# HGRN2 mixer of a hybrid decoder step: decay products from level to level in place of logs, scans and exponentials, in one stage

### Which function is being tuned?

```python
log_f = jnp.logaddexp(jnp.log(lbh), jnp.log1p(-lbh) + jax.nn.log_sigmoid(hd(f)))
S, o = hgrn2_scan(S0, jax.nn.silu(hd(q)), -jnp.expm1(log_f), hd(i), log_f)
o = rms(o) * gn * jax.nn.silu(hd(g))
return o.reshape(B, T, C).astype(u.dtype) @ w_o, S

def step(S, inp):                       # one chunk of tokens
    qc, kc, vc, gc = inp
    b = jnp.cumsum(gc, axis=2)
    o = jnp.einsum('bhtd,bhdv->bhtv', qc * jnp.exp(b), S)
    rel = b[:, :, :, None, :] - b[:, :, None, :, :]
    dec = jnp.where(tri, jnp.exp(jnp.where(tri, rel, 0.0)), 0.0)
    att = jnp.einsum('bhtd,bhtsd,bhsd->bhts', qc, dec, kc)
    o = o + jnp.einsum('bhts,bhsv->bhtv', att, vc)
    bl = b[:, :, -1:]
    S = jnp.exp(bl[:, :, 0])[..., None] * S + jnp.einsum('bhsd,bhsv->bhdv', kc * jnp.exp(bl - b), vc)
    return S, o
```

### Which lines change?

The seven phases become two. `b`, `QD`, `KD`, `t1`, `t2` go; `QA`, a `tree` of decay products over blocks of 2 to 128 tokens, and both halves of the sample state (`low`, `high`) come. SEGS are now three: chunk 0, chunk 1, sample.

- In the projection phase POOL multiplies QA = q*w for each head and then makes the tree, seven multiplications, each of neighbouring products of the level below. SP issues a read of 2 MB (`low`) after the 17th quarter.
- In the one phase that follows, a round's factors are those of the round before times one product of the tree: `lengthen` multiplies the later blocks of QA, `shrink` the earlier blocks of k, both in place, 512 numbers per partition and chunk. DVE does `lengthen` for chunk 0, POOL the rest. There are no logs, scans or exponentials in the rounds, and products and picks wait for each chunk apart.
- The transposes, and the sample's heads (`decode` on PE, `mask` on ACT in eight parts, `carry` on DVE in eight parts), stand between the rounds, as the table `decoded` says: head 0 in round 2, two heads each in rounds 3, 4 and 5, head 7 in round 6.
- `decode` writes its products to banks 5 and 6 alone, and waits for the `carry` of the head before (`grown`).
- Behind round 7 come the chunks' outputs and states, and the norm in five units of a bank each, one of them the sample; ACT's Ln and Exp now alternate three times in place of once. The store of the prompt's state S1 is the last DMA of the phase.

```diff
+                    if n == 16:
+                        sp.dma_start(low[:, :, :], dram["hgrn_s0"][0]).then_inc(ch.s0_loaded, 16)
...
+            @s["block"].gpsimd
+            def _(pool):
+                for t in range(KT):
+                    pool.wait_ge(s["shaped"], t + 1)
+                    pool.tensor_tensor(QA[:, t, :], q[:, t, :], w[:, t, :], ALU.mult).then_inc(s["grown"], 1)
+                for n, h in enumerate(sizes):
+                    below = spans(h // 2)[:, :, 0:2 * sizes[h]].rearrange("p k (m two) -> p k m two", two=2)
+                    pool.tensor_tensor(spans(h).unsqueeze(3), below[:, :, :, 0:1], below[:, :, :, 1:2], ALU.mult).then_inc(s["grown"], 1)
+                    pool.wait_ge(s["grown"], KT + n + 1)
...
+        decoded = {2: (0,), 3: (1, 2), 4: (3, 4), 5: (5, 6), 6: (7,)}
...
+                def products(r, seg):
+                    if r:
+                        pe.wait_ge(picked[seg], r)
+                    if r >= 2:
+                        pe.wait_ge(late[seg], r - 1)
+                        pe.wait_ge(early[seg], r - 1)
+                    T, per = SEGS[seg][1], HG if seg == 2 else 4
+                    qq = QA if r else q
+                    for h in range(HG):
+                        out = ch.bank[2 * seg + h // per][0:T, h % per * T:(h % per + 1) * T]
+                        mm = pe.matmul(out, k[:, h, tokens_of(seg)], qq[:, h, tokens_of(seg)], start=True, stop=True)
+                    mm.then_inc(prod[seg], 1)
...
+                def decode(h):
+                    pe.wait_ge(ch.s0_loaded, 16 * (h // 4 + 1))
+                    pe.matmul(ch.bank[4][:, h * NS:(h + 1) * NS], vtok[0:NS, 2, cols(h)], atts[:, h * NS:(h + 1) * NS], start=True, stop=False, skip_group_check=True)
+                    for b_ in range(DB):
+                        pe.matmul(ch.bank[4][:, h * NS + DT * b_:h * NS + DT * (b_ + 1)], S0(h)[:, b_ * P:(b_ + 1) * P],
+                                  QA[:, h, SEQ + DT * b_:SEQ + DT * (b_ + 1)], start=False, stop=(b_ == DB - 1), skip_group_check=True)
+                    pe.wait_ge(s["masked"], h + 1)
+                    if h:
+                        pe.wait_ge(s["grown"], h)
+                    for f in range(2):
+                        mm = pe.matmul(ch.bank[5 + f][:, :], ktok[0:NS, 2, cols(h)], vm[h % 2][:, 4 * f:4 * f + 4, :].rearrange("p b v -> p (b v)"), start=True, stop=True)
+                    mm.then_inc(s["u_done"], 1)
...
+                def lengthen(r, seg):
+                    h = 1 << (r - 1)
+                    first_, second = halves_of(QA, seg, h)
+                    by = span(h, seg).rearrange("p k (m two) -> p k m two", two=2)[:, :, :, 0:1].broadcast_to(tuple(second.shape))
+                    dve.wait_ge(prod[seg], r + 1)
+                    if r > 1:
+                        dve.wait_ge(late[seg], r - 1)
+                    dve.tensor_tensor(second, second, by, ALU.mult).then_inc(late[seg], 1)
+
+                def carry(h):
+                    dve.wait_ge(s["u_done"], h + 1)
+                    for b_ in range(DB):
+                        st = S0(h)[:, b_ * P:(b_ + 1) * P]
+                        ins = dve.scalar_tensor_tensor(st, st, ends[:, h, b_:b_ + 1], ch.bank[5 + b_ // 4][:, b_ % 4 * P:(b_ % 4 + 1) * P], ALU.mult, ALU.add)
+                    ins.then_inc(s["grown"], 1)
...
+                for r in range(ROUNDS):
+                    if r < 3:
+                        pick(r, 2)
+                    if r:
+                        lengthen(r, 0)
+                    pick(r, 0)
+                    pick(r, 1)
+                    for h in decoded.get(r, ()):
+                        carry(h)
...
+                mean(3)
+                mean(4)
+                close(1)
+                close(2)
+                dve.wait_ge(s["s2_done"], 1)
+                for h in range(HG):
+                    dve.scalar_tensor_tensor(S1[:, cols(h)], S1[:, cols(h)], span(CH, 1)[:, h, 0:1],
+                                             ch.bank[5 + 2 * (h // 4)][:, h % 4 * P:(h % 4 + 1) * P], ALU.mult, ALU.add).then_inc(s["s2_made"], 1)
+                close(3)
+                close(4)
...
+                for r in range(1, ROUNDS):
+                    if r < 3:
+                        shrink(r, 2)
+                        lengthen(r, 2)
+                    shrink(r, 0)
+                    shrink(r, 1)
+                    lengthen(r, 1)
```

More of the change, by code:

```diff
@@ L591, in _, with halves_of @@
                 dve.wait_ge(s["final"], KT)
-SEGS = [(0, CH), (CH, CH)] + [(SEQ + DT * b, DT) for b in range(DB)]
-def pairs(a, t0, n, half):
+SEGS = [(0, CH), (CH, CH), (SEQ, NS)]
+def halves_of(a, seg, half):
+    t0, n = SEGS[seg]
     v = a[:, :, t0:t0 + n].rearrange("p h (m two f) -> p h m two f", two=2, f=half)
-    return v[:, :, :, 1, :], v[:, :, :, 0, :], v[:, :, :, 0, half - 1:half]
-def groups(level):
-    return [(0, SEQ, 0)] + ([(SEQ, NS, SEQ // 2)] if 2 << level <= DT else [])
+    return v[:, :, :, 0, :], v[:, :, :, 1, :]
 def hgrn_mixer(ch, i):
@@ L621, in hgrn_mixer @@
         bank = lambda n: ch.bank[n % 7][:, 0:N]
-        with Phase(nc, "dve act_lb max_done done taken felt high_made split x_high x_low" + RMS) as s:
+        with Phase(nc, "dve act_lb max_done done taken felt shaped grown high_made split x_high x_low" + RMS) as s:
             @s["block"].sync
@@ L732, in _, with turned @@
             @s["block"].scalar
             def _(act):
[L734 to L741, removed]
+                def turned(n):
+                    src, seg, half = TURNS[n]
+                    T = SEGS[seg][1]
+                    act.wait_ge(s["turned"], n + 1)
+                    act.activation((vtok if src == "v" else ktok)[0:T, seg, half * 512:(half + 1) * 512], ch.bank[turn_bank[n]][0:T, :], ACT.Copy).then_inc(s["tok_copied"], 1)
@@ new lines, in _ @@
+                mask(0)
+                for n in range(2, 6):
+                    turned(n)
+                mask(1)
+                turned(6)
+                turned(7)
+                for h in range(2, HG):
+                    mask(h)
+                square(0)
+                turned(8)
+                turned(9)
+                square(1)
+                square(2)
+                turned(10)
+                root((0,))
+                square(3)
+                square(4)
+                turned(11)
@@ L743, in _ @@
+                root((1, 2))
+                root((3, 4))
+                act.wait_ge(s["rooted"], 5)
             @s["block"].vector
             def _(dve):
[L745 to L775, removed]
@@ L795, in _ @@
[L795 to L805, removed]
-                        pool.tensor_tensor(out, anchor.broadcast_to(tuple(early.shape)), early, ALU.subtract).then_inc(s["earlier"], 1)
@@ new lines, in lengthen @@
+                def lengthen(r, seg):
+                    h = 1 << (r - 1)
+                    first_, second = halves_of(QA, seg, h)
+                    by = span(h, seg).rearrange("p k (m two) -> p k m two", two=2)[:, :, :, 0:1].broadcast_to(tuple(second.shape))
+                    pool.wait_ge(prod[seg], r + 1)
+                    if r > 1:
+                        pool.wait_ge(late[seg], r - 1)
+                    pool.tensor_tensor(second, second, by, ALU.mult).then_inc(late[seg], 1)
```

416 lines of the change are left out of this document (187 added, 229 removed).

### What does the profiler show before the change?

One profiled execution on the slowest core, in us unless ns is written; L12 is line 12 of the kernel. 1 busy time (PEld: TensorE's weight loads), 2 busy tenths in 40 slices (PEclk: granted clock), 3 DMA queues, 4 the chain that ended last, 5 costly groups with the idle time before them and its releaser, 6 DMA issues. The chain is left out here.

```text
span 3038.0 us, 43050 instructions
## 1 busy us (share of the span) xinstructions
PE 2561.6 (84%) x16814; PEld 2278.2 (75%) x16814; DVE 1618.9 (53%) x2568; ACT 1025.4 (34%) x1767; POOL 195.7 (6%) x219
## 2 busy tenths in 40 slices
PE   7997678999683878787999964879999997678998
PEld 7886546999662877436999964679999885547998
DVE  5343635655637654368645665366555434635645
ACT  3212523543342111104543531145433213424533
POOL 2000001001000000001002022010020000001002
PEclk9797878999896988558999987679999797888999
DMA  7441373554330000003554420235545343263552
GB/s 253 156 135 61 134 248 96 167 163 150 98 115 0 1 1 1 32 28 94 172 163 144 157 65 1 99 114 172 165 141 181 128 135 124 89 231 121 166 163 84
DMA packets 108825, 360.86 MB, mean 119 GB/s; under 512 B 12756, under 2 KB 13524, under 8 KB 105044
## 3 DMA queue, kind: packets, MB, share of 16 engines
q1 hardware_dynamic: 106324, 353.95, 36.0%
q10 hardware_dynamic: 2304, 4.20, 0.4%
HBM read 346.13 MB, written 28.61 MB: 123 GB/s over the span
## 5 line engine op out<-in xcount | busy, mean ns | idle before, releaser
L284 DVE TENSOR_TENSOR parts<-ring,parts 128x1024 fp32r<-128x1024 f32 x416 | 518.7, 1250 | 379.5 <-ACT parts L277 379.5
L277 ACT ACTIVATE parts<-ring 128x1024 fp32r<-128x1024 f32 x416 | 438.2, 1057 | 510.4 <-PE bank L293 480.8
L291 PE MATMUL bank<-xh,parts 128*128 128x288 f32 x1472 | 439.9, 299 | 19.3 <-DVE parts L284 18.9
L292 PE MATMUL bank<-xl,parts 128*128 128x288 f32 x1472 | 435.2, 296 | 0.0
L293 PE MATMUL bank<-xh,parts 128*128 128x288 f32 x1472 | 433.8, 295 | 0.0
L291 PE MATMUL bank<-hidden_high,parts 128*128 128x288 f32 x1280 | 383.6, 300 | 34.5 <-DVE hidden_low L554 34.5
L292 PE MATMUL bank<-hidden_low,parts 128*128 128x288 f32 x1280 | 381.6, 298 | 0.0
L293 PE MATMUL bank<-hidden_high,parts 128*128 128x288 f32 x1280 | 380.1, 297 | 0.0
L291 PEld LDWEIGHTS bank<-xh,parts 128*128 128x128 f32 x1472 | 276.9, 188 | 22.1 <-issue 20.4
L293 PEld LDWEIGHTS bank<-xh,parts 128*128 128x128 f32 x1472 | 278.2, 189 | 0.0
L292 PEld LDWEIGHTS bank<-xl,parts 128*128 128x128 f32 x1472 | 277.5, 188 | 0.6
(11 more groups left out here) (460 smaller groups left out, 4077.0 us busy)
## 6 DMA issues: line engine op xcount, KB each, us to landing
ring<-in_wts SPq DMA_DIRECT2D x430, 512.0 KB, 4.4
xp<-in_cmp SPq DMA_DIRECT2D x112, 256.0 KB, 2.9
raw<-in_slc SPq DMA_DIRECT2D x64, 256.0 KB, 3.5
shared<-in_slc SPq DMA_DIRECT2D x64, 256.0 KB, 3.4
out_win_out<-in_win SPq DMA_DIRECT2D x16, 1016.0 KB
raw<-in_winT SPq DMA_DIRECT2D x8, 1024.0 KB, 7.1
shared<-in_winT SPq DMA_DIRECT2D x8, 1024.0 KB, 6.7
w<-in_w SPq DMA_DIRECT2D x2, 2048.0 KB, 9.5
```

Source lines behind the costliest of these rows:

```text
L277: act.activation(hl[:, n % depth, 0, :], slot(ch, t), ACT.Copy).then_inc(made, 1)
L284: dve.tensor_tensor(hl[:, at, 1, :], slot(ch, t), hl[:, at, 0, :].bitcast(F32), ALU.subtract).then_inc(split, 1)
L291: pe.matmul(out, wh, src_h(k), start=(start and k == 0), stop=False)
L292: pe.matmul(out, wh, src_l(k), start=False, stop=False)
```

### How long did it take before?

| | us |
|---|---|
| median of 3 runs (lowest, highest) | 3042.02 (3041.86, 3042.46) |
| the profiled execution, its own time | 3039.79 |
| its span in the trace | 3038.0 |
| PE busy in the span | 2561.6 |
| DVE busy | 1618.9 |
| ACT busy | 1025.4 |
| POOL busy | 195.7 |

### What happened to the run time?

Faster: a run takes 3.6% less time than it did.

Changed kernel: 2934.29 us, median of 4 runs (2932.46 to 2935.34); beside it before: 3042.24 us (4 runs). Ratio 0.9642, 95% interval 0.9626 to 0.9659: 3.6% faster. 2938 was forecast.

A forecast was written before the change was run, and what follows sets the result against it. Rounds were taken as bound by latency, the sample by PE, one behind the other. The new stage, 18.2 + 4.1 + 52.8 + 10.1 + 6.0 + 25.5 = 116.7 us for 220.8, saves 104.1: 2938 us, range 2915 to 2972.

The forecast's parts named there:

- Rounds 0 to 2: First product to first sample head: 17.2 us of PE work plus 1.0 waiting for ACT's copies, 18.2 us.
- Head 0: Sample head in round 2, expected to run at the upper clock: 4.1 us.
- A head at the upper clock: One sample head on PE at 2.4 GHz: 4.1 us, estimated mostly by halving slow rows.
- Rounds 3 to 5: Each round: products 6.0, first head 4.1, second head at the lower clock 7.5; 17.6 us, three times 52.8.
- Rounds 6 and 7: Round 6 is products 6.0 and a head 4.1; round 7 is products alone, 6.0 us.
- Carry hidden: DVE's carry of a head, 3.03 us, is hidden beside the next head's first part, about 4.0 at 1.2 GHz.
- Lock: DVE and POOL multiplications delay each other in rounds 1, 2, 7: 0 to 3.8 us, 1 taken as covered.
- Masks on ACT: Eight mask instructions per sample head on ACT, 1.6 to 3.6 us a head, lying beside the head.
- Tail: Last product to trunk: PE 14.9, means and closes 4.0, S1 updates 3.0, store and barrier 3.6; 25.5 us.
- Projection: POOL's QA and tree and the 2 MB read fit the projection phase: zero cost; 17 us without cover.
- the clock that stays up: Rival: PE never idles long, heads 4.1 and products 3.8; stage 98.5 us, kernel 2920; chance 0.08.
- The clock that stays down from the first head on: Rival: heads hold the clock at 0.50, heads 7.5, products 6.8; stage 148.8 us, kernel 2970; chance 0.16.

The follow-up runs named there:

- e1: Against the changed kernel, all eight sample heads and their carries moved behind round 7; 2943.54 us, stage 11.0 us longer.
- e5: Against the changed kernel, each of a carry's eight instructions waits for the one before; 2930.28 us, stage 1.2 us shorter.
- e12: Against the kernel with all heads behind the rounds, a round's products wait until both chunks are picked and multiplied; 2969.63 us.

### Why was the prediction right, point by point?

- **What bounds:** right. Rounds that were bound by latency are bound by PE; removing POOL or slowing the carry by 0.88 us a head changes the stage by +0.6 and -1.2 us. What the prediction says of the heads, that they fill the gaps of the rounds, is the smaller part: by e1 the new rounds leave few gaps, and of the 11.0 us that the heads' place is worth 7.0 are the clock and 4.0 waits.
- **Rounds 0 to 2:** 17.42 for 18.2; the wait for ACT's copies was 0.72, not 1.0.
- **Head 0:** 5.22 for 4.1: the clock fell in its wide part (3.08 for 1.89). This is the one term that was clearly too low.
- **A head at the upper clock:** 4.03 for 4.1, though the trace of before had none; half of the slow rows was the right reading.
- **Rounds 3 to 5:** 52.2 for 52.8. Products 5.93, 6.27, 5.11 for 6.0, first heads 4.03, 5.62, 4.04 for 4.1, second 6.38, 7.61, 7.19 for 7.5. That the sum is so near is in part luck: single terms miss by up to 1.5 us, to both sides, and e5 comes to 51.2 with another pattern of the clock.
- **Rounds 6 and 7:** 9.58 and 5.31 for 10.1 and 6.0.
- **Carry hidden:** right, but with the 3.03 that the prediction gave it, it would not have been: e5 shows 0.69 of PE's waiting. The second head's first part was put at 4.0 us; where the clock falls within it, it takes 2.7 (1819.32 to 1821.99).
- **Lock:** DVE's `lengthen` took 2.04 in round 1 and 0.90 in round 2 where it is 0.69 otherwise: 1.56 in all, 1 taken. The two rows of round 1, DVE's and POOL's, start together:

```profile
1794.73 2.04 DVE L967 TENSOR_TENSOR QA<-QA,w 128x512 f32<-128x512 f32 x1 [1.01 <-PE bank L798]
```

```profile
1794.71 1.51 POOL L1034 TENSOR_TENSOR k<-k,w 128x512 f32<-128x512 f32 x1 [0.99 <-PE bank L798]
```

It delayed no product: PE's only wait in rounds 0 to 2 is the 0.72 for ACT. From round 3 on it is POOL's first instruction that is longer, 1.56 to 1.67 against 1.05 to 1.15, above the 1.0 to 1.3 that the prediction named; it costs nothing there.
- **Masks on ACT:** 2.44 a head, in the bounds of 1.6 to 3.6, and covered.
- **Tail:** 23.05 for 25.5, the largest miss: PE's part 13.5 for 14.9, the updates 2.15 for 3.03, waits 3.76 for 4.0, store and barrier 3.64 for 3.6. Two terms were mis-sized. In PE's part the last pick and two groups of transposes take 0.87 for 1.5, since the pick of chunk 0 ends beside the products of chunk 1; and a set of eight matmuls was put at its row's duration, 1.95, where the next starts after 1.79. For the updates, was taken for a price of the work, when it holds a wait after each instruction.
- **Projection:** zero, as forecast (385.83 and 385.85 us, above). QA took 0.81 a head; the 0.92 of the prediction is shown with no working, and a straight line through the earlier trace rows gives 0.80. The tree took 8.0 us where 6 were estimated, and ended at 1771.3, well ahead of the phase's end.
- **The total:** 2934.29 for 2938. The stage was 3.9 us better than forecast, 2.5 of it in the tail; the profiled execution's span fell by 104.6, 3.4 less than the stage, and this remainder lies in the spread named above.
- **Rivals:** the clock that stays up is refuted. In the second heads of rounds 4 and 5 PE was busy without a pause, and the granted clock, ahead of the DMA share, was:

```profile
1837.98:1845.20 7.22, 7.22 (x22) 4.65 (x21) 2.00 (x8) 2.29 (x8) 0.00 (x0) 0.50 0.18 73
1854.58:1861.54 6.96, 6.96 (x22) 4.40 (x21) 2.12 (x8) 2.40 (x8) 0.00 (x0) 0.52 0.19 75
```

The clock that stays down from the first head on is refuted by the 1.95 and 1.98 us of first heads. POOL never set the end in the changed kernel; in e12 it did, at 1.06 to 1.60 us an instruction in rounds 4 to 7, and that kernel is still faster than before.

What stays open is which property of a head's matmuls takes the clock down. Doubling the number of thin or of wide ones wasn't tried; dense ones between them held it a little longer in one pair of three.

### What carries over to other kernels?

Where the engines of a stage take turns, shorten the chain first and let its halves run apart: here that, with fewer phases, was worth 97 us. Then place independent work between, and cost it at both clocks: it was worth another 11, of which 7 were the clock and 4 waits. Before you take a duration from a row, see whether its instructions wait for one another: the wait is part of the price. And where the clock changes within the stage, a few microseconds in one run of one order aren't a gain: repeat it against the same kernel.

### What was not expected of the hardware?

- The granted clock falls with PE busy in every microsecond (0.50 above), and the same instructions cost 3.84 and 1.98 us in one execution, 5.47 and 3.60 in another.
- Eight updates of DVE that read a PSUM bank (the carry) take 2.15 us in a row, 3.03 when each waits for the one before: 0.11 us a wait (0.88/8).
